# The down projection of a feed-forward layer as a two by two block product with seven multiplications

## The chip, the cores and the metric

The kernel is one program on one core of one Trainium2 chip. The metric is the device time of one execution in microseconds (us); the time given is the median over runs. TensorE is PE in the profile, VectorE is DVE, ScalarE is ACT, GpSimd is POOL and the queue that issues the loads is SP.

## The reference, cut to what matters

The reference computes two transformer blocks on 512 tokens of width 1024: a block with latent attention and a Fourier mixer, then a block with block-sparse attention and gated linear attention, which ends in a feed-forward layer with a hidden width of 4096. Everything is float32. The change is in this last layer alone:

```
# second_block, one layer; D_FF = 4 * D_MODEL = 4096
        n2 = rms_norm_2(h, norm2_g[layer])
        h = h + jnp.square(jax.nn.relu(n2 @ w_up[layer])) @ w_down[layer]
    return h
```

So there are two matrix products of 512 x 1024 x 4096, and the row norm of `h` comes ahead of the first.

## The kernel before

Each float32 product is made of three TensorE products: an operand x is split into a rounded part "hi" (type fp32r, written by ScalarE as a copy) and a rest "lo" = x - hi, and hi·hi, hi·lo and lo·hi are added up in PSUM (the function `three`). So each weight tile costs a load, a ScalarE copy (`split_hi`, L796) and a subtraction on GpSimd (`split_lo`, L686), and each activation tile costs a ScalarE copy and a VectorE subtraction.

The activations lie turned: features on the partitions, tokens along the free axis (`HT`, 8 chunks of 128 features x 512 tokens, holds the residual). A product with a tile of 128 output features (`product`, L2141) is 8 contraction chunks x 3 matmuls of 128 x 128 weights, with 512 tokens moving. Weight tiles of 128 x 1024 numbers (512 KB) go through two raw buffers and four hi and lo buffers. The row norm is not put on the input of the up projection. As relu and square pass a positive factor on, the result of the down projection is multiplied by rstd squared (`RS`).

The layer goes in four quarters of 1024 hidden features (`quarter(i)`, a hardware loop of three and one written out). In each quarter TensorE makes 8 up tiles and 8 down tiles: 2 x 8 x 24 matmuls. Behind an up tile ScalarE takes relu out of PSUM into `E` (L1399) and writes the square's hi part (L1402); VectorE squares `E` once more (L2104) and subtracts (L2106, `UL`). Behind a down tile VectorE multiplies PSUM by `RS` (L2115) and adds the result to `HT` (L2116). The order on each engine is the order of the code; engines wait for each other on semaphores only. At the end, the residual is turned back: 32 transposes of 128 x 128 on TensorE (L2791, 16 of them ahead of the last down tiles), copies out of PSUM, and eight stores of 256 KB.

## Time and profile before

| | |
|---|---|
| median of 3 runs | 1344.19 us (1341.53 to 1344.24) |
| profiled execution, span | 1339.6 us |
| PE busy | 1316.1 us, 98% of the span, 6739 matmuls |
| PE weight loads busy | 1098.7 us, 82% |
| DVE busy | 721.1 us, 54% |
| ACT busy | 606.3 us, 45% |
| POOL busy | 502.4 us, 38% |
| mean granted TensorE clock | 0.997 of full speed |

The profile is of one execution. The span runs from its first to its last instruction; its median of runs is 4.6 us above that span. Matmuls are pipelined and their ends are modelled, so a matmul shown as 389 ns long may follow the one before it by much less: the pace is read from how many start in a stretch of time.

### The profile page before, as it was taken

How to read it: one execution, taken by the hardware profiler on the slowest of the kernel's cores; microseconds unless marked ns; L12 is line 12 of the kernel's file. 1: busy time of each engine (PE TensorE's matmuls, PEld its weight loads, DVE VectorE, ACT ScalarE, POOL GpSimd, SP SyncE). 2: the span in 40 equal slices, each digit the busy share in tenths (PEclk: the TensorE clock that was granted, in tenths of full speed). 3: DMA queues.
4: the chain of work that ended last, by engine and by line, in shares of the span. 5: the costliest groups of instructions: out<-in, count | busy, mean ns of one | idle time of the engine just before them, and what ended most of it. 6: DMA issues, size and time to landing. Idle time of an engine off the chain costs nothing.

```text
span 1339.6 us, 17951 instructions
## 1 busy us (share of the span) xinstructions
PE 1316.1 (98%) x6739; PEld 1098.7 (82%) x6739; DVE 721.1 (54%) x1037; ACT 606.3 (45%) x1000; POOL 502.4 (38%) x235
## 2 busy tenths in 40 slices
PE   9999999999999999999999999999999999999998
PEld 4688788889888888877789889888888888888887
DVE  2795777765745338778647325316446253352442
ACT  5554677744433444756654534533343132232321
POOL 0243011146522494322234334344654444444441
PEclk9999999999999999999999999999999999999999
DMA  9962001176322152411223222233333333333331
GB/s 344 325 205 80 1 22 32 33 246 197 95 79 63 32 159 79 109 48 48 62 63 96 79 78 79 79 94 96 92 95 109 96 94 94 94 95 99 104 94 63
DMA packets 206471, 135.71 MB, mean 101 GB/s; under 512 B 10154, under 2 KB 187931, under 8 KB 206412
## 3 DMA queue, kind: packets, MB, share of 16 engines
q1 hardware_dynamic: 206210, 134.86, 33.3%
q8 instruction: 38, 0.62, 0.2%
q14 instruction: 21, 0.17, 0.0%
q10 hardware_dynamic: 202, 0.06, 0.0%
HBM read 130.18 MB, written 4.72 MB: 101 GB/s over the span
## 4 chain that ended last, share of the span: by engine, by line
PE 82%; DVE 6%; ACT 5%; DMA 3%; issue 2%; POOL 1%; SPq 0%; DVEq 0%; ACTq 0%; POOLq 0%
PE psum L2134 26%; PE psum L2136 25%; PE psum L2135 25%; DMA w_raw<-in_fno_w_in 1%; POOL w_lo L686 1%; DMA ada_w<-in_w_ada 1%; PE psum L2190 1%; PE psum L2344 1%; ACT w_hi L796 1%; DVE neg_max L1605 1%; DVE m_turned_lo L1888 1%; ACT probs L949 1%; PE psum L2334 0%; PE psum L2335 0%; ACT probs L944 0%
## 5 line engine op out<-in xcount | busy, mean ns | idle before, releaser
L686 POOL TENSOR_TENSOR w_lo<-w_raw,w_hi 128x1024 fp32r<-128x1024 f32 x180 | 440.6, 2451 | 671.1 <-ACT w_hi L796 543.6
L2134 PE MATMUL psum<-u_hi,w_hi 128*128 128x512 f32 (+1 forms) x968 | 368.3, 381 | 1.8 <-ACT gated L1326 1.6
L2135 PE MATMUL psum<-u_lo,w_hi 128*128 128x512 f32 (+1 forms) x968 | 362.1, 374 | 0.0
L2136 PE MATMUL psum<-u_hi,w_lo 128*128 128x512 f32 (+1 forms) x968 | 362.1, 374 | 0.0
L796 ACT ACTIVATE w_hi<-w_raw 128x1024 fp32r<-128x1024 f32 x180 | 189.5, 1057 | 200.1 <-PE psum L2136 155.6
L2134 PEld LDWEIGHTS psum<-u_hi,w_hi 128*128 128x128 f32 x968 | 182.6, 189 | 37.7 <-issue 2.3
L2136 PEld LDWEIGHTS psum<-u_hi,w_lo 128*128 128x128 f32 x968 | 182.4, 188 | 32.8
L2135 PEld LDWEIGHTS psum<-u_lo,w_hi 128*128 128x128 f32 x968 | 182.7, 189 | 30.6 <-issue 0.2
L2134 PE MATMUL psum<-y_hi,w_hi 128*128 128x512 f32 x416 | 162.4, 390 | 1.4 <-DVE y_lo L1896 1.4
L2136 PE MATMUL psum<-y_hi,w_lo 128*128 128x512 f32 x416 | 161.9, 389 | 0.0
L2135 PE MATMUL psum<-y_lo,w_hi 128*128 128x512 f32 x416 | 161.9, 389 | 0.0
L2134 PEld LDWEIGHTS psum<-y_hi,w_hi 128*128 128x128 f32 x416 | 78.1, 188 | 18.2 <-DVE y_lo L1896 1.8
L2135 PEld LDWEIGHTS psum<-y_lo,w_hi 128*128 128x128 f32 x416 | 78.1, 188 | 16.4 <-issue 0.2
L2136 PEld LDWEIGHTS psum<-y_hi,w_lo 128*128 128x128 f32 x416 | 78.1, 188 | 16.2
L2106 DVE TENSOR_TENSOR u_lo<-squares,u_hi 128x512 fp32r<-128x512 f32 x32 | 71.7, 2240 | 24.0 <-ACT u_hi L1402 23.9
L2115 DVE TENSOR_TENSOR ff_scaled<-psum,rstd 128x512 f32<-128x512 f32 x31 | 21.4, 692 | 114.6 <-PE psum L2136 114.6
L1399 ACT ACTIVATE stage<-psum 128x512 f32<-128x512 f32 x32 | 19.2, 599 | 101.6 <-PE psum L2136 97.4
L710 POOL TENSOR_TENSOR w_lo<-w_raw,w_hi 128x768 fp32r<-128x768 f32 x8 | 14.8, 1848 | 105.8 <-ACT w_hi L900 105.8
L2104 DVE TENSOR_TENSOR squares<-stage 128x512 f32<-128x512 f32 x32 | 25.9, 809 | 50.8 <-ACT stage L1399 50.1
L2134 PE MATMUL psum<-w_hi,u_hi 128*128 128x256 f32 x128 | 36.3, 284 | 0.6 <-DVE gv_lo L1996 0.6
L697 POOL TENSOR_TENSOR sq_sum<-sq_sum,squares 128x512 f32<-128x512 f32 x20 | 25.9, 1296 | 28.9 <-ACT squares L1110 12.5
L2135 PE MATMUL psum<-w_lo,u_hi 128*128 128x256 f32 x128 | 36.2, 283 | 0.0
(473 smaller groups left out, 2194.4 us busy)
## 6 DMA issues: line engine op xcount, KB each, us to landing
w_raw<-in_w_in SPq DMA_DIRECT2D x52, 512.0 KB, 3.8
w_raw<-in_w_up SPq DMA_DIRECT2D x32, 512.0 KB, 4.0
w_raw<-in_w_down SPq DMA_DIRECT2D x32, 512.0 KB, 3.6
ada_back<-in_w_ada SPq DMA_DIRECT2D x7, 2048.0 KB, 11.3
w_raw<-in_fno_w_in SPq DMA_DIRECT2D x16, 512.0 KB, 3.8
ada_w<-in_w_ada SPq DMA_DIRECT2D x3, 2048.0 KB, 14.3
w_raw<-in_mla_w_in SPq DMA_DIRECT2D x11, 512.0 KB, 5.3
w_raw<-in_mla_w_out SPq DMA_DIRECT2D x8, 512.0 KB, 3.8
```

The lines of the kernel that those rows point to most:

```text
L686: pool.tensor_tensor(WL[:, j, :], RAW[:, j % 2, :], f(WH[:, j, :]), ALU.subtract).then_inc(lo_done, 1)
L697: pool.tensor_tensor(ACC[:], ACC[:], SQ[:, slot, :], ALU.add).then_inc(norm["acc"], 1)
L710: pool.tensor_tensor(WL[:, h % 4, 0:768], RAW[:, h % 2, 0:768], f(WH[:, h % 4, 0:768]), ALU.subtract).then_inc(lo_done, 1)
L796: act.activation(WH[:, j, :], RAW[:, j % 2, :], ACT.Copy).then_inc(hi_done, 1)
L949: act.activation(PA[:, q % 2, :], PA[:, q % 2, :], ACT.Copy, scale=PSUM_[:, 2 + q % 2:3 + q % 2]).then_inc(s_scaled, 1)
L1399: act.activation(E[:, b % 2, :], bank(j), ACT.Relu).then_inc(f_r, 1)
L2104: link(v.tensor_tensor(SQ[:, b % 2, :], E[:, b % 2, :], E[:, b % 2, :], ALU.mult))
L2106: v.tensor_tensor(UL[:, b, :], SQ[:, b % 2, :], f(UH[:, b, :]), ALU.subtract).then_inc(f_ylo, 1)
L2115: link(v.tensor_tensor(FTMP[:, b % 2, :], bank(b % 4), RS[:], ALU.mult))
L2134: pe.matmul(out, ah, bh, start=first, stop=False)
L2135: pe.matmul(out, ah, bl, start=False, stop=False)
L2136: return pe.matmul(out, al, bh, start=False, stop=last)
```

## The change

The layer goes in eight phases of 512 hidden features instead of four quarters of 1024. In each phase the up projection makes 4 tiles as before (24 matmuls each). The down projection of a phase, (512 tokens x 512 hidden) times (512 hidden x 1024 outputs), is seen as a product of 2 x 2 blocks: tokens halved, hidden features halved, outputs halved. It is done with seven block products instead of eight (M1 to M7, in the order M1, M2, M6, M5, M7, M4, M3), from sums and differences of blocks:

- weight side, on blocks B11, B12, B21, B22 of 256 x 512: M5 = B12 - B11, M6 = B22 - (M5), M7 = B22 - B12, M4 = B21 - (M6); M1, M2 and M3 take B11, B21 and B22 as they are. These four differences are made by VectorE (`down_sum`, 128 x 1024 each).
- hidden side, on blocks a11, a12, a21, a22: M5 = a21 + a22, M6 = (M5) - a11, M7 = a11 - a21, M3 = a12 - (M6); M1, M2 and M4 take a11, a12 and a22. Four VectorE operations of 128 x 512 (`hidden_sum`).
- each of the seven pairs is split into hi and lo: weights by ScalarE (`down_hi`) and, for the rest, by GpSimd (M1, M7, M2, M3) or VectorE (M5, M6, M4); hidden sides by ScalarE (`hidden_hi`) and VectorE (`hidden_lo`).

A block product is 2 halves of tokens (p) x 2 contraction chunks x 3 matmuls. Now the hidden features are the stationary operand (128 x 128) and the weights move (512 columns), so the result has tokens on its partitions. The residual has therefore to lie that way too: TensorE turns it ahead of the layer's work (`turn_residual`, 8 groups of 4 transposes, among the first two up tiles), VectorE copies it to `ROWS`, and the 16 transposes and copies at the end of the kernel go, with those 16 ahead of them. The factor rstd squared becomes a number for each partition, so the add is one VectorE instruction (`add`, scalar_tensor_tensor out of PSUM). M1, M6 and M7 add up in the same two PSUM banks, with `add` instructions after each of the three; M5 and M3 share two more; M2 and M4 add up over all the phases in four banks of their own, and are added once, in the last phase. The scalar factor is computed on 128 x 4 numbers instead of 128 x 512. The down weights are loaded in blocks of 512 KB into two sets of buffers, not through the raw buffers.

The core of the diff (the removed lines stand in the listing above; renamed semaphores, the buffers' addresses, the stores and the code that the words above tell are left out, and indentation is shortened):

```diff
+M1, M2, M6, M5, M7, M4, M3 = range(7)
+POOL_LO, VECTOR_LO = (M1, M7, M2, M3), (M5, M6, M4)
...
+    return {M2: 4, M4: 6, M5: 2, M3: 2}.get(x, 0) + p
...
+    def down_set(n):
+        for k, x in ((B11, M1), (B12, M7), (B22, M3), (B21, M2)):
+            if n >= 2:
+                sp.wait_ge(f_mm, ff_no(n - 2, x))
+            down_block(n, k)
+    up_tile(0, 0)
+    up_tile(0, 1)
+    sp.wait_ge(x_e, KC)
+    down_set(0)
+    up_tile(0, 2)
+    up_tile(0, 3)
+    for n in range(1, PHASES):
+        for j in range(3):
+            up_tile(n, j)
+        if n == 1:
+            sp.wait_ge(out_t, 2 * TT)
+        down_set(n)
+        up_tile(n, 3)
...
+    def low(n, x):
+        pool.wait_ge(d_hi2, HI0 + 7 * n + x + 1)
+        pool.wait_ge(d_sum, SUMS0 + 4 * n + {M1: 1, M2: 4, M7: 3, M3: 3}[x])
+        pool.tensor_tensor(down_lo(n, x)[:], down_raw(n, x)[:], f(WDH[:, x, :, :]), ALU.subtract).then_inc(d_lop, 1)
+    for n in range(PHASES):
+        if n:
+            for j in range(1, HID):
+                up_lo(n, j)
+        up_lo(n + 1, 0)
+        for x in POOL_LO:
+            low(n, x)
...
+    def squared(n, j):
+        t = HID * n + j
+        act.wait_ge(tile_done, FF + t + 1)
+        act.activation(E[:, t % 2, :], bank(up_bank(n, j)), ACT.Relu).then_inc(f_r, 1)
+        act.wait_ge(f_r, t + 1)
+        if n and j == 0:
+            act.wait_ge(f_sum, 4 * n)
+            act.wait_ge(f_lo2, 7 * (n - 1) + 1)
+        act.activation(HF[:, j, :], E[:, t % 2, :], ACT.Square).then_inc(f_sq, 1)
...
+    def hidden_hi(n, x):
+        act.wait_ge(f_sq, HID * n + (2 if x == M1 else 4))
+        if x in (M6, M5, M7, M3):
+            act.wait_ge(f_sum, 4 * n + {M5: 1, M6: 2, M7: 3, M3: 4}[x])
...
+    def down_hi(n, x):
+        if n:
+            act.wait_ge(f_mm, ff_no(n - 1, x))
+        if x in (M1, M2, M3):
+            act.wait_ge(d_full[n % 2][{M1: B11, M2: B21, M3: B22}[x]], FULL0[n % 2][{M1: B11, M2: B21, M3: B22}[x]] + 16 * (n // 2 + 1))
+        else:
+            act.wait_ge(d_sum, SUMS0 + 4 * n + {M5: 1, M6: 2, M7: 3, M4: 4}[x])
+        act.activation(WDH[:, x, :, :], down_raw(n, x)[:], ACT.Copy).then_inc(d_hi2, 1)
+    squared(0, 0)
+    up_hi(1, 0)
+    for x in range(7):
+        down_hi(0, x)
+    for n in range(PHASES):
+        squared(n, 1)
+        hidden_hi(n, M1)
+        up_hi(n + 1, 1)
+        squared(n, 2)
+        up_hi(n + 1, 2)
+        squared(n, 3)
+        for x in range(1, 7):
+            hidden_hi(n, x)
+        up_hi(n + 1, 3)
+        if n < PHASES - 1:
+            squared(n + 1, 0)
+            up_hi(n + 2, 0)
+            for x in range(7):
+                down_hi(n + 1, x)
...
+    def down_sum(n, x):
...
+        a, b = {M5: (raw(B12), raw(B11)), M6: (raw(B22), WS[M5][:]), M7: (raw(B22), raw(B12)),
+                M4: (raw(B21), WS[M6][:])}[x]
+        v.tensor_tensor(down_raw(n, x)[:], a, b, ALU.subtract).then_inc(d_sum, 1)
...
+    def low(n, x):
+        v.wait_ge(d_hi2, HI0 + 7 * n + x + 1)
+        v.wait_ge(d_sum, SUMS0 + 4 * n + {M5: 2, M6: 4, M4: 4}[x])
+        v.tensor_tensor(down_lo(n, x)[:], down_raw(n, x)[:], f(WDH[:, x, :, :]), ALU.subtract).then_inc(d_lov, 1)
...
+    def hidden_sum(n, x):
+        v.wait_ge(f_sq, HID * n + 4)
+        if x == M6 or x == M3:
+            v.wait_ge(f_sum, 4 * n + {M6: 1, M3: 2}[x])
...
+        if x == M5:
+            ins = v.tensor_tensor(slot(M5), a21, a22, ALU.add)
...
+    def hidden_lo(n, x):
+        v.wait_ge(f_hi, 7 * n + x + 1)
+        if x in (M6, M5, M7, M3):
+            v.wait_ge(f_sum, 4 * n + 4)
+        src = {M1: a11, M2: a12, M4: a22}[x] if x in (M1, M2, M4) else HS[:, x, :, :]
+        v.tensor_tensor(HAL[:, x, :, :], src, f(HAH[:, x, :, :]), ALU.subtract).then_inc(f_lo2, 1)
...
+    def add(n, x, p, m, half):
+        v.wait_ge(f_mm, ff_no(n, x, p))
+        if n == 0 and x == M1 and p == 0:
+            v.wait_ge(r_copied, COPIED0 + 2 * TT)
+            v.wait_ge(c_rstd, RSTD0 + 3)
+        if counted[0]:
+            v.wait_ge(f_add, ADDED0 + counted[0])
+        cols = slice(half * T, (half + 1) * T)
+        v.scalar_tensor_tensor(ROWS[:, m, cols], bank(ff_bank(x, p)), RSC[:, m:m + 1], ROWS[:, m, cols], ALU.mult, ALU.add)\
+            .then_inc(f_add, 1)
+        counted[0] += 1
...
+    down_sum(0, M5)
+    down_sum(0, M6)
+    rows_copied(0)
+    down_sum(0, M7)
+    down_sum(0, M4)
+    low(0, M5)
+    low(0, M6)
+    low(0, M4)
+    rows_copied(4)
+    for n in range(PHASES):
+        nxt = n < PHASES - 1
+        hidden_lo(n, M1)
+        for x in (M5, M6, M7, M3):
+            hidden_sum(n, x)
+        for x in range(1, 7):
+            hidden_lo(n, x)
+        for p in range(2):
+            add(n, M1, p, p, 0)
+        if not nxt:
+            for p in range(2):
+                add(n, M2, p, p, 0)
+        for p in range(2):
+            add(n, M6, p, p, 1)
+        for p in range(2):
+            add(n, M5, p, p + 2, 1)
+        if nxt:
+            down_sum(n + 1, M5)
+            down_sum(n + 1, M6)
+        for p in range(2):
+            add(n, M7, p, p + 2, 0)
+            add(n, M7, p, p + 2, 1)
+        if nxt:
+            down_sum(n + 1, M7)
+            down_sum(n + 1, M4)
+        else:
+            for p in range(2):
+                add(n, M4, p, p + 2, 0)
+        for p in range(2):
+            add(n, M3, p, p, 1)
+        if nxt:
+            low(n + 1, M5)
+            low(n + 1, M6)
+            low(n + 1, M4)
...
+    def up(n, j):
+        if n and j == 0:
+            if n >= 2:
+                pe.wait_ge(f_add, ADDED0 + added(n - 2, M3))
+            else:
+                pe.wait_ge(f_r, 3)
+        elif n:
+            pe.wait_ge(f_add, ADDED0 + (added(n - 1, M7, j - 1) if j < 3 else added(n - 1, M3, 0)))
+        first = n == 0 and j == 0
+        product(FF + HID * n, None, YH, YL, ready=norm["lo"] if first else None, before=so_far(2, "lo"), out=up_bank(n, j), slot=j)
+    def turn_residual(g):
+        if g >= 4:
+            pe.wait_ge(r_copied, COPIED0 + g - 3)
+        m, half = g // 2, g % 2
+        for c in range(4):
+            mm = pe.transpose(bank(4 + g % 4, P, c * P), HT[:, 4 * half + c, m * P:(m + 1) * P], IDENT[:])
+        mm.then_inc(out_t, 1)
+    def down(n, x, p):
+        if p == 0:
+            if x in VECTOR_LO:
+                pe.wait_ge(d_lov, LOV0 + 3 * n + VECTOR_LO.index(x) + 1)
+            else:
+                pe.wait_ge(d_lop, LOP0 + 4 * n + POOL_LO.index(x) + 1)
+            pe.wait_ge(f_lo2, 7 * n + x + 1)
+        if x == M1:
+            pe.wait_ge(f_r, HID * n + p + (2 if n else 1))
+        elif x == M5:
+            pe.wait_ge(f_r, HID * n + 4 + p if n < PHASES - 1 else HID * PHASES)
+        elif x == M6:
+            pe.wait_ge(f_add, ADDED0 + added(n, M1, p))
+        elif x == M7:
+            pe.wait_ge(f_add, ADDED0 + added(n, M6, p))
+        elif x == M3:
+            pe.wait_ge(f_add, ADDED0 + added(n, M5, p))
+        elif n == 0:
+            pe.wait_ge(r_copied, COPIED0 + 2 * TT)
+        for k in range(2):
+            s = slice(p * P, (p + 1) * P)
+            first = k == 0 and (x == M1 or x == M5 or (n == 0 and x in (M2, M4)))
+            mm = three(bank(ff_bank(x, p)), HAH[:, x, k, s], HAL[:, x, k, s], WDH[:, x, k, :], down_lo(n, x)[:, k, :],
+                       first, k == 1, more=True)
+        mm.then_inc(f_mm, 1)
+    up(0, 0)
+    pe.wait_ge(norm["acc"], so_far(2, "acc") + KC + 2)
     for m in range(TT):
-        if m == 2:
-            pe.wait_ge(f_h, 4 * KC + 1)
-        turn_out(1, m, 3, 4)
+        mm = pe.matmul(bank(2, 2, 2 * m), ACC[:, m * P:(m + 1) * P], ONES[:, 0:2], start=True, stop=True)
+    mm.then_inc(c_ss, 1)
+    for g in range(4):
+        turn_residual(g)
+    up(0, 1)
+    for g in range(4, 2 * TT):
+        turn_residual(g)
+    pe.wait_ge(c_rstd, RSTD0 + 1)
+    for n in range(PHASES):
+        for j in range(2 if n == 0 else 1, HID):
+            up(n, j)
+        if n < PHASES - 1:
+            up(n + 1, 0)
+        for x in range(7):
+            for p in range(2):
+                down(n, x, p)
```

VectorE in the kernel before, at the end of the up tiles and the start of the down tiles of a quarter (`squares` and `u_lo` are `SQ` and `UL`, `stage` is `E`, `ff_scaled` is `FTMP`):

```order
L2104 TENSOR_TENSOR squares<-stage 128x512 [waits relu_done]
L2106 TENSOR_TENSOR u_lo<-squares,u_hi 128x512 [waits relu_sq_hi,vector_steps]
L2104 TENSOR_TENSOR squares<-stage 128x512 [waits relu_done]
L2106 TENSOR_TENSOR u_lo<-squares,u_hi 128x512 [waits relu_sq_hi,vector_steps]
L2115 TENSOR_TENSOR ff_scaled<-psum,rstd 128x512 [waits tile_done]
L2116 TENSOR_TENSOR residual<-ff_scaled,residual 128x512 [waits vector_steps]
```

VectorE in the changed kernel, a whole middle phase (`relu_squared` is `HF`, `hidden_lo` is `HAL`, `out_rows` is `ROWS`, `ff_products` counts finished block products):

```order
L2255 TENSOR_TENSOR hidden_lo<-relu_squared,hidden_hi 128x512 [waits hidden_hi]
L2240 TENSOR_TENSOR hidden_sum<-relu_squared 128x512 [waits relu_squared]
L2242 TENSOR_TENSOR hidden_sum<-hidden_sum,relu_squared 128x512 [waits hidden_sums,relu_squared]
L2244 TENSOR_TENSOR hidden_sum<-relu_squared 128x512 [waits relu_squared]
L2246 TENSOR_TENSOR hidden_sum<-relu_squared,hidden_sum 128x512 [waits hidden_sums,relu_squared]
L2255 TENSOR_TENSOR hidden_lo<-relu_squared,hidden_hi 128x512 [waits hidden_hi]
L2255 TENSOR_TENSOR hidden_lo<-hidden_sum,hidden_hi 128x512 [waits hidden_sums,hidden_hi] x3
L2255 TENSOR_TENSOR hidden_lo<-relu_squared,hidden_hi 128x512 [waits hidden_hi]
L2255 TENSOR_TENSOR hidden_lo<-hidden_sum,hidden_hi 128x512 [waits hidden_sums,hidden_hi]
L2268 SCALAR_TENSOR_TENSOR out_rows<-psum,row_rstd,out_rows 128x512 [waits ctx_scaled_then_ff_added,ff_products] x6
L2217 TENSOR_TENSOR down_sum_247<-down_set_232,down_set_231 128x1024 [waits x_loaded1_then_down1,x_loaded0_then_down0,ff_products]
L2217 TENSOR_TENSOR down_sum_248<-down_set_234,down_sum_247 128x1024 [waits cols_transposed_then_down_sums,ctx_loaded_then_down3,ff_products]
```

Behind these come four more `out_rows` adds, two more `down_sum` differences, two more adds and three `down_sum_lo` subtractions of 128 x 1024. Where VectorE had 32 such instructions in a quarter of 1024 hidden features, it has 30 in a phase of 512; and all the hidden features' instructions stand ahead of the adds.

GpSimd in the changed kernel, one middle phase (`w_lo` are the up weights, `down_lo` the down weights' rests):

```order
L762 TENSOR_TENSOR w_lo<-w_raw,w_hi 128x1024 [waits w_hi_done] x4
L862 TENSOR_TENSOR down_lo_set_243<-down_set_235,down_hi 128x1024 [waits cols_transposed_then_down_sums,mod0_done_then_down_hi]
L862 TENSOR_TENSOR down_lo_set_244<-down_set_236,down_hi 128x1024 [waits cols_transposed_then_down_sums,mod0_done_then_down_hi]
L862 TENSOR_TENSOR down_lo_set_245<-down_set_237,down_hi 128x1024 [waits cols_transposed_then_down_sums,mod0_done_then_down_hi]
L862 TENSOR_TENSOR down_lo_set_246<-down_set_238,down_hi 128x1024 [waits cols_transposed_then_down_sums,mod0_done_then_down_hi]
```

It had 16 of them in a quarter, one for each tile of 24 matmuls; it has 8 in a phase, four of them for down weights, and they now wait for the differences that VectorE makes.

ScalarE in the changed kernel, from the last up tile of a phase on:

```order
L1477 ACTIVATE stage<-psum 128x512 [waits tile_done]
L1482 ACTIVATE relu_squared<-stage 128x512 [waits relu_done]
L1494 ACTIVATE hidden_hi<-relu_squared 128x512 [waits relu_squared]
L1494 ACTIVATE hidden_hi<-hidden_sum 128x512 [waits hidden_sums,relu_squared] x3
L1494 ACTIVATE hidden_hi<-relu_squared 128x512 [waits relu_squared]
L1494 ACTIVATE hidden_hi<-hidden_sum 128x512 [waits hidden_sums,relu_squared]
L878 ACTIVATE w_hi<-w_raw 128x1024 [waits raw_full1]
L1477 ACTIVATE stage<-psum 128x512 [waits tile_done]
L1482 ACTIVATE relu_squared<-stage 128x512 [waits hidden_lo,hidden_sums,relu_done]
L878 ACTIVATE w_hi<-w_raw 128x1024 [waits raw_full0]
L1504 ACTIVATE down_hi<-down_set_231 128x1024 [waits x_loaded0_then_down0,ff_products]
```

Before, an up tile had one `stage`, one `w_hi` and one `u_hi` here; now the last up tile of a phase is followed by six more `hidden_hi`, and two `w_hi` with the next tile's relu and square stand between those and the seven `down_hi`.

## Rows read from the trace of the kernel before

**Rows 1.** The page's busy times: busy us (share of the span) and instructions.
```profile
PE 1316.1 (98%) x6739; PEld 1098.7 (82%) x6739; DVE 721.1 (54%) x1037; ACT 606.3 (45%) x1000; POOL 502.4 (38%) x235
```
**Rows 2.** Stretches of the layer: busy (instructions), granted clock, DMA share, GB/s.
```profile
1050.00:1100.00 50.00, 50.00 (x222) 41.40 (x221) 19.95 (x18) 14.57 (x19) 22.55 (x10) 1.00 0.32 94
```
**Rows 3.** ScalarE in order of time, behind two neighbouring tiles.
```profile
1303.77 1.06 ACT L796 ACTIVATE w_hi<-w_raw 128x1024 fp32r<-128x1024 f32 x1 [4.38 <-PE psum L2136]
1309.21 1.06 ACT L796 ACTIVATE w_hi<-w_raw 128x1024 fp32r<-128x1024 f32 x1 [4.38 <-PE psum L2136]
```
**Rows 4.** TensorE in order of time, two neighbours of 512 and 256 columns.
```profile
1319.66 0.39 PE L2136 MATMUL psum<-u_hi,w_lo 128*128 128x512 f32 x1
...
1331.77 0.28 PE L2134 MATMUL psum<-u_hi,w_hi 128*128 128x256 f32 x1
1331.89 0.28 PE L2135 MATMUL psum<-u_lo,w_hi 128*128 128x256 f32 x1
```
**Rows 5.** Groups by form, 870 to 1300 us: xcount, busy us, mean ns.
```profile
L796 ACT ACTIVATE w_hi<-w_raw 128x1024 fp32r<-128x1024 f32 x79 | 83.5, 1057 | 135.6 <-PE psum L2136 135.5
L2106 DVE TENSOR_TENSOR u_lo<-squares,u_hi 128x512 fp32r<-128x512 f32 x32 | 71.7, 2240 | 24.0 <-ACT u_hi L1402 23.9
L1402 ACT ACTIVATE u_hi<-stage 128x512 fp32r<-128x512 f32 x32 | 19.9, 621 | 0.0
L1399 ACT ACTIVATE stage<-psum 128x512 f32<-128x512 f32 x32 | 19.2, 599 | 101.6 <-PE psum L2136 97.4 <-DVE u_lo L2106 4.2
```
**Rows 6.** VectorE in order of time: start us, us [idle before, releaser].
```profile
1001.48 0.68 DVE L2104 TENSOR_TENSOR squares<-stage 128x512 f32<-128x512 f32 x1
1002.19 0.69 DVE L2106 TENSOR_TENSOR u_lo<-squares,u_hi 128x512 fp32r<-128x512 f32 x1
1002.80 0.69 DVE L2104 TENSOR_TENSOR squares<-stage 128x512 f32<-128x512 f32 x1
1003.82 2.48 DVE L2106 TENSOR_TENSOR u_lo<-squares,u_hi 128x512 fp32r<-128x512 f32 x1 [0.33 <-ACT u_hi L1402]
1006.22 2.88 DVE L2104 TENSOR_TENSOR squares<-stage 128x512 f32<-128x512 f32 x1
```
**Rows 7.** GpSimd in order of time, the same stretch.
```profile
1003.28 5.28 POOL L686 TENSOR_TENSOR w_lo<-w_raw,w_hi 128x1024 fp32r<-128x1024 f32 x2 [2.99 <-ACT w_hi L796]
1010.87 2.40 POOL L686 TENSOR_TENSOR w_lo<-w_raw,w_hi 128x1024 fp32r<-128x1024 f32 x1 [2.31 <-ACT w_hi L796]
```
**Rows 8.** VectorE with one operand in PSUM, around 402 us.
```profile
402.44 0.69 DVE L1766 TENSOR_TENSOR stage<-psum,gated 128x512 f32<-128x512 f32 x1 [0.19 <-PE psum L2136]
```
**Rows 9.** GpSimd around 402 us.
```profile
402.01 2.41 POOL L686 TENSOR_TENSOR w_lo<-w_raw,w_hi 128x1024 fp32r<-128x1024 f32 x1 [9.75 <-ACT w_hi L796]
```
**Rows 10.** Chain that ended last, in time: start us, us, what (front of the layer).
```profile
991.98 0.86 PE psum L2450 x2
```
**Rows 11.** The same chain at the end.
```profile
1320.06 1.75 PE psum L2791 x16
...
1333.01 1.54 PE psum L2791 x14
...
1335.27 0.60 DVEq L142
```
**Rows 12.** VectorE groups by form, whole span.
```profile
L1791 DVE SCALAR_TENSOR_TENSOR residual<-psum,ada_lat,residual 128x512 f32 x8 | 6.0, 752 | 10.9 <-PE psum L2136 10.9
L1452 DVE TENSOR_TENSOR ada_second_lo<-ada_w,ada_second_hi 128x1024 fp32r<-128x1024 f32 x4 | 4.6, 1220 | 6.9 <-ACT ada_second_hi L843 6.9
```
**Rows 13.** VectorE after a tile's last matmul.
```profile
1320.10 0.69 DVE L2115 TENSOR_TENSOR ff_scaled<-psum,rstd 128x512 f32<-128x512 f32 x1 [4.03 <-PE psum L2136]
```
**Rows 14.** ScalarE in order of time, 1001 to 1011 us.
```profile
1001.65 0.60 ACT L1399 ACTIVATE stage<-psum 128x512 f32<-128x512 f32 x1 [4.18 <-DVE u_lo L2106]
1002.15 1.05 ACT L796 ACTIVATE w_hi<-w_raw 128x1024 fp32r<-128x1024 f32 x1
...
1009.73 1.05 ACT L796 ACTIVATE w_hi<-w_raw 128x1024 fp32r<-128x1024 f32 x1
```

273 lines of the change are left out of this document (123 added, 150 removed).

## The prediction, made before the changed kernel was run

> **What bounds the kernel now.** First the page's busy times: TensorE is busy 1316.1 of 1339.6 us, VectorE 54% of the span and GpSimd 38% [rows 1]. Then the stretches of the layer: TensorE starts 222 matmuls in 50 us, is never idle, and its granted clock is 1.00 [rows 2]. Its pace is best read from what follows a tile: ScalarE's work behind two neighbouring tiles of 24 matmuls starts 5.44 us apart [rows 3], so a matmul of 512 columns costs 5.44 / 24 = 0.2267 us; those of 256 columns start 0.12 apart [rows 4]. The layer is bound by the number of TensorE's instructions, and a removed one is worth 0.2267 us until something else comes last. What could is VectorE or GpSimd, so I read their work in order of time.
>
> **The two exclude each other.** A VectorE subtraction of 128 x 512 with both operands in SBUF takes 0.69 us, but 2240 ns in the mean of the 32 `u_lo` [rows 5, 6]. One starts at 1003.82, behind the start of GpSimd's pair of subtractions (1003.28, 5.28 us for two of 2.40), and ends at 1006.30; the next starts at 1006.22 and ends at 1009.10, after the pair's second has ended at 1008.56 [rows 6, 7]. So one waits for the other's whole instruction, and where both have work queued they take turns: one of VectorE's gets in between two of GpSimd's, whose pair grew by 0.48. With one operand in PSUM VectorE does not wait: 0.69 us, wholly inside a GpSimd subtraction [rows 8, 9]. The Trainium skill ("SBUF — State Buffer", Who interferes with whom) has this as a rule: a VectorE instruction with two SBUF inputs contends with a GpSimd instruction that reads SBUF, the one issued first holds the port for its whole instruction and the other fully blocks. The trace agrees (2.48 instead of 0.69). It is the rule that speaks against this change, which gives VectorE more of just such instructions.
>
> **TensorE's sum.** The layer's first matmul starts two tiles ahead of the norm's sums: 991.98 [rows 10] - 2 x 5.44 = 981.1. The slot of its last one ends at 1333.0, where the last transposes begin [rows 11]. Between them stand 1512 x 0.2267 = 342.8, 48 halves x 0.12 = 5.8, the sums 0.86 and 16 transposes 1.75 [rows 10, 11]: 351.2 of 351.9, so next to nothing waits. Afterwards: 32 up tiles x 24 = 768, and 8 phases x 7 products x 2 x 2 x 3 = 672 for the down side. I price the latter alike, as shape and type are those of before (128 x 128 stationary, 512 moving); two of 256 columns, 0.24, would be the upper end: 8.9 more. 1440 x 0.2267 = 326.4. The sums become four matmuls with two moving columns, which no row shows: between nothing and 0.43 each (half of the 0.86), I take 0.12, the 256-column pace, 0.5 in all. 32 transposes ahead, at 1.75 for 16: 3.5. Together 330.4, to which the waits come.
>
> **A middle phase** is 4 x 5.44 + 7 x 2.72 = 40.8 us of TensorE. ScalarE has 11 x 1.06 (up and down weights) + 8 x 0.6 (relu, square) + 7 x 0.62 = 20.8 and room. GpSimd has 8 x 2.40 = 19.2. VectorE has 11 of 128 x 512 at 0.69 = 7.6, 7 of 128 x 1024 at 1.22 = 8.5, and 12 adds at 0.75 (as the `residual` out of PSUM) = 9.0 [rows 5, 6, 12]: 25.1. The part that excludes each other is 19.2 + 7.6 + 8.5 = 35.3 of 40.8. It fits, with little room, so the places matter.
>
> Let t = 0 be the slot's end of the last up tile of the phase. Another engine starts 0.21 later (1319.66 + 0.23 to 1320.10 [rows 4, 13]). ScalarE's relu and square are done at 1.5. VectorE's `hidden_sum` M5 starts at 1.6; at a pitch of 0.61, or 0.71 where one needs the one before [rows 6], M6 2.3, M7 2.9, M3 3.5. The `hidden_lo` follow: M2 4.1, M6 4.7, M5 5.4, M7 6.0, M4 6.6, M3 7.2. ScalarE meanwhile starts `hidden_hi` M6 at 3.2 (behind the second sum), goes on at 0.50 [rows 14], and makes the next up tile's hi part from 5.75 to 6.8. GpSimd's `w_lo` comes 0.09 behind it (1009.73 + 1.05 to 1010.87 [rows 7, 14]), at 6.9. That is 0.3 after M4 got in and 0.3 before M3 would: M3 stands until GpSimd is done at about 9.6 and ends at 10.2. The adds of M1, which read PSUM, stand behind it in VectorE's order: the first is done at 10.9, seen at 11.0. TensorE wants it for M6 at 5.44 + 2 x 2.72 = 10.9. A stall of 0.1 to 0.5; I take 0.3, in phases 1 to 6: 1.8.
>
> Is the rest in time? From t = 17 on VectorE has adds, four differences and three lo parts, and GpSimd four lo parts that need the differences: first difference at about 18 (behind the M5 adds), third at 23.3, GpSimd's M7, M2 and M3 from 25.8 on with VectorE's three in between (1.0 to 1.2 each), all done near 36. Then GpSimd's two `w_lo` of the up tiles, the later to 41.2; the next phase's sums want VectorE at 40.8 + 0.3 + 1.6 = 42.7. So 1.5 us are left over. The loads are of 512 KB as before; a down set's buffers come free with the products two phases back and are read 30 us later, so they hide.
>
> **First phase.** Nothing ahead of it covers the down weights' parts. From 988 on VectorE has 8 copies (5.5 us at 0.69) and 7 wide instructions (8.5), in turns with up to seven of GpSimd's (16.8). All in series would end at 1019; as the copies read PSUM and GpSimd's later ones stay behind, I get its sums from 1013.5 on, where the squares allow 1008.5. TensorE is at M2 at 981.1 + 0.5 + 3.5 + 5 x 5.44 + 2.7 = 1015.0, and its `hidden_lo` is there at 1016.9; the M1 add comes 0.4 to 3.5 after M6 wants it. Stall from 1 to 6, taken as 3.5.
>
> **Last phase.** No up tile covers it. `hidden_lo` M2 is seen at 4.9 and wanted at 2.7: 2.2. M6 wants the M1 add at 7.6; `hidden_lo` M3, with GpSimd at rest, ends at 7.9, the add is seen at 8.7: 1.1. Together 3.3.
>
> **Tail.** Before, 6.6 us from 1333.0 to 1339.6: transposes, a copy, and 4.33 from the copy's end at 1335.27 to the end [rows 11]. Afterwards 0.21, an add of 0.75 and the same 4.33: 5.3.
>
> **Sum.** 981.1 + 330.4 + 3.5 + 1.8 + 3.3 + 5.3 = 1325.4 for the profiled span, 14.2 less than 1339.6. The median of the runs stands 4.6 above that span (1344.19): 1330.0. So 96 matmuls fewer would be 21.8, and about 8.6 of it go into waits.
>
> **Rivals.** Late VectorE: the 1.5 us left over are used up because a change of turns costs more than I read off one pair; 0.2 more each, eight times a phase, is 1.6, the hidden sums then slip and the stall is 1.0 to 1.6 instead of 0.3. 6 x 1 = 6 more: 1336. For it speaks the small room, against it that VectorE catches up whenever TensorE stalls.
>
> GpSimd first: its `w_lo` comes ahead of M4. The margin of 0.3 us hangs on a chain of nine instructions on each side. M4 then waits from 6.6 to 9.3, gets in, and the second `w_lo`, ready at 9.0, goes ahead of M3, which ends at 12.9; the add is seen at 13.6, a stall of 2.8, 2.5 more than mine. 6 x 2.5 = 15: 1345, no change. By the Trainium skill's rule (same page and section) the order of issue alone decides this one.
>
> Slower, one behind the other: the adds do not contend, but stand in order behind a blocked instruction, so that VectorE and GpSimd never overlap. A phase then needs 19.2 + 25.1 = 44.3 us instead of 40.8, 3.5 x 7 = 24.5 in place of my 1.8: 1352.7. It decides once GpSimd always has work as VectorE starts one of the excluding kind. Against it: GpSimd waits for ScalarE and for the differences through much of a phase, and there the adds run beside nothing.
>
> Better than my sum: M3 gets in ahead of GpSimd and the first phase loses 1 only: 1330.0 - 1.8 - 2.5 = 1325.7.
>
> **Chances and range.** My sum, 1327 to 1333: 0.50. Late VectorE, 1333 to 1340: 0.20. GpSimd first: 0.15. One behind the other: 0.08. Better: 0.07. The range, 1326 to 1345, leaves out the fourth, half of the third and a little of the last: under 0.2. A measurement can tell 0.2% from no change, 2.7 us, so "same" is 1341.5 to 1346.9. Faster: the first two, the last, and a small part of the third, 0.79. Same: most of the third, 0.11. Slower: the fourth and what of the third has a longer first phase, 0.10.
>
> **What the profile would show.** If right: in each middle phase one `hidden_lo` of about 3 us, the seventh (M3), beside a `w_lo`; and TensorE's only wait, some tenths, at the first matmul of M6, for VectorE's add. Waits of 2 to 3 us there and two long `hidden_lo` would mean GpSimd came first; sums that start more than 1.6 behind the up tile mean a late VectorE; GpSimd and VectorE busy in turns through the whole phase, the slower rival. In the first phase a wait near 2 us at M2, in the last 2.2 at M2 and 1.1 at M6. I am wrong altogether if TensorE waits for loads, if the 84 down matmuls take more than 19.1 us without a wait, or if it waits at up tiles for banks that the M7 and M3 adds free.

## The result: 1323.84 us, 19.0 us less than before

| | before | after |
|---|---|---|
| median of the runs, us | 1342.86 (1340.14 to 1344.24, 4 runs) | 1323.84 (1321.94 to 1324.64, 4 runs) |
| profiled span, us | 1339.6 | 1322.3 |

The measured ratio is 0.9864, 95% interval 0.9847 to 0.9881 (the two medians alone give 0.9858). The forecast was 1330.0 us with a range from 1326: the direction and the bound were right, the gain was larger than forecast and the time fell below the range.

The page's busy times after, which answer to [rows 1]:

```profile
span 1322.3 us, 17724 instructions
PE 1294.4 (98%) x6625; PEld 1079.5 (82%) x6625; DVE 832.2 (63%) x1157; ACT 660.0 (50%) x1074; POOL 539.3 (41%) x235
```

TensorE lost 21.7 us of work, VectorE gained 111 us and GpSimd 37, and TensorE is as fully busy as before. The stretches after (busy and count for TensorE, its weight loads, VectorE, ScalarE, GpSimd; granted clock, DMA share, GB/s), beside [rows 2]:

```profile
1000.00:1020.00 20.00, 19.54 (x87) 15.87 (x86) 19.90 (x17) 11.95 (x19) 14.82 (x6) 1.00 0.48 156
1060.00:1101.00 41.00, 41.00 (x183) 33.95 (x182) 31.34 (x31) 19.89 (x27) 24.47 (x9) 1.00 0.35 103
```

A whole middle phase passes without idle time. All that TensorE waits for in the layer (us in total, times, the longest):

```profile
PE psum L2325 <- DVE hidden_lo L2255: 2.1, 1, 2.1
PE psum L2325 <- DVE out_rows L2268: 1.4, 2, 0.7
PE psum L2325 <- issue: 0.5, 1, 0.5
```

These are four waits: two in the first phase (at 1018.07 and 1021.78), two in the last (at 1301.52 and 1305.19), none in the phases between. The view counts idle time from a matmul's modelled end, 0.39 behind its start, though matmuls start 0.2267 apart. Counted by starts the four cost 0.70, 0.96, 2.29 and 0.91 us, the slower matmul behind each included: 4.9 in all.

The groups of the layer after (xcount, busy us, mean ns, idle before):

```profile
L862 POOL TENSOR_TENSOR down_lo_set<-down_set,down_hi 128x1024 fp32r<-128x1024 f32 x32 | 100.5, 3163 | 68.5 <-DVE down_sum L2217 45.2 <-ACT down_hi L1504 23.3
L2268 DVE SCALAR_TENSOR_TENSOR out_rows<-psum,row_rstd,out_rows 128x512 f32<-128x512 f32 x100 | 74.9, 749 | 39.7 <-PE psum L2327 35.0
L2223 DVE TENSOR_TENSOR down_sum_lo<-down_sum,down_hi 128x1024 fp32r<-128x1024 f32 x24 | 69.8, 2958 | 0.0
L2255 DVE TENSOR_TENSOR hidden_lo<-relu_squared,hidden_hi 128x512 fp32r<-128x512 f32 x24 | 31.8, 1326 | 0.0
L2255 DVE TENSOR_TENSOR hidden_lo<-hidden_sum,hidden_hi 128x512 fp32r<-128x512 f32 x32 | 20.6, 684 | 0.0
```

The adds cost 749 ns where 0.75 was taken from [rows 12]. The row to look at is the last: the lo parts of M3, M6, M5 and M7 take 684 ns in the mean of all 32. None was ever blocked, and the forecast had M3's blocked, to about 3 us, in every middle phase. The turns were taken elsewhere, by `down_sum_lo` (2958 instead of 1220) and `down_lo_set` (3163), where TensorE waits for neither.

VectorE in one middle phase; t = 0 of the forecast is 1092.58 here:

```profile
1094.09 0.69 DVE L2240 TENSOR_TENSOR hidden_sum<-relu_squared 128x512 f32<-128x512 f32 x1 [3.95 <-ACT relu_squared L1482]
...
1096.69 0.68 DVE L2255 TENSOR_TENSOR hidden_lo<-relu_squared,hidden_hi 128x512 fp32r<-128x512 f32 x1
1097.30 1.89 DVE L2255 TENSOR_TENSOR hidden_lo<-hidden_sum,hidden_hi 128x512 fp32r<-128x512 f32 x3
1099.10 0.69 DVE L2255 TENSOR_TENSOR hidden_lo<-relu_squared,hidden_hi 128x512 fp32r<-128x512 f32 x1
1099.70 0.69 DVE L2255 TENSOR_TENSOR hidden_lo<-hidden_sum,hidden_hi 128x512 fp32r<-128x512 f32 x1
1100.31 1.60 DVE L2268 SCALAR_TENSOR_TENSOR out_rows<-psum,row_rstd,out_rows 128x512 f32<-128x512 f32 x2
```

and GpSimd beside it:

```profile
1099.41 5.61 POOL L762 TENSOR_TENSOR w_lo<-w_raw,w_hi 128x1024 fp32r<-128x1024 f32 x2 [7.02 <-ACT w_hi L878]
```

The walk's times hold to 0.1 us: the first sum at 1.5 (forecast 1.6), M2's lo part at 4.1 (4.1), M4's at 6.5 (6.6), M3's at 7.1 (7.2), GpSimd at 6.8 (6.9). GpSimd's start stands 0.29 ahead of M3's, as forecast, and still M3 went first: the first of the two `w_lo` took 3.25 us instead of 2.40, so it stood for 0.85 us, to about the end of M3. All seven phases in which GpSimd has such work show this.

### The profile page after: what moved, and what is told of

It reads as the page before. It is cut to its first block, busy times and chain, and to the rows that moved or that the text cites. A ratio compares the mean times of both kernels' runs of the same rounds, so it can differ in the third digit from the quotient of the medians.

```text
span 1322.3 us, 17724 instructions
## 1 busy us (share of the span) xinstructions
PE 1294.4 (98%) x6625; PEld 1079.5 (82%) x6625; DVE 832.2 (63%) x1157; ACT 660.0 (50%) x1074; POOL 539.3 (41%) x235
## 4 chain that ended last, share of the span: by engine, by line
PE 79%; DVE 8%; ACT 5%; DMA 3%; issue 3%; POOL 1%; SPq 0%; DVEq 0%; ACTq 0%; POOLq 0%
PE psum L2325 25%; PE psum L2327 24%; PE psum L2326 24%; DMA ada_w<-in_w_ada 1%; DMA w_raw<-in_fno_w_in 1%; POOL w_lo L762 1%; PE psum L2383 1%; PE psum L2537 1%; ACT w_hi L878 1%; DVE hidden_lo L2255 1%; DVE neg_max L1714 1%; DVE m_turned_lo L1997 1%; DVE down_sum_lo L2223 1%; ACT probs L1031 1%; PE psum L2527 0%
## 5 line engine op out<-in xcount | busy, mean ns | idle before, releaser
L762 POOL TENSOR_TENSOR w_lo<-w_raw,w_hi 128x1024 fp32r<-128x1024 f32 x148 | 377.4, 2555 | 543.2 <-ACT w_hi L878 501.0
L2325 PE MATMUL psum<-u_hi,w_hi 128*128 128x512 f32 (+1 forms) x704 | 266.8, 379 | 1.9 <-ACT gated L1408 1.5
L2326 PE MATMUL psum<-u_lo,w_hi 128*128 128x512 f32 (+1 forms) x704 | 261.5, 371 | 0.0
L2327 PE MATMUL psum<-u_hi,w_lo 128*128 128x512 f32 (+1 forms) x704 | 261.5, 371 | 0.0
L2325 PEld LDWEIGHTS psum<-u_hi,w_hi 128*128 128x128 f32 x704 | 133.0, 189 | 26.8 <-issue 2.2
L862 POOL TENSOR_TENSOR down_lo_set<-down_set,down_hi 128x1024 fp32r<-128x1024 f32 x32 | 100.5, 3163 | 68.5 <-DVE down_sum L2217 45.2
L2268 DVE SCALAR_TENSOR_TENSOR out_rows<-psum,row_rstd,out_rows 128x512 f32<-128x512 f32 x100 | 74.9, 749 | 39.7 <-PE psum L2327 35.0
L2325 PE MATMUL psum<-down_hi,hidden_hi 128*128 128x512 f32 x224 | 87.5, 390 | 3.9 <-DVE hidden_lo L2255 2.1
L2327 PE MATMUL psum<-down_hi,hidden_lo 128*128 128x512 f32 x224 | 87.2, 389 | 0.0
L2223 DVE TENSOR_TENSOR down_sum_lo<-down_sum,down_hi 128x1024 fp32r<-128x1024 f32 x24 | 69.8, 2958 | 0.0
```

Of the source, the lines that this page charges most:

```text
L762: pool.tensor_tensor(WL[:, j, :], RAW[:, j % 2, :], f(WH[:, j, :]), ALU.subtract).then_inc(lo_done, 1)
L862: pool.tensor_tensor(down_lo(n, x)[:], down_raw(n, x)[:], f(WDH[:, x, :, :]), ALU.subtract).then_inc(d_lop, 1)
L2223: v.tensor_tensor(down_lo(n, x)[:], down_raw(n, x)[:], f(WDH[:, x, :, :]), ALU.subtract).then_inc(d_lov, 1)
L2268: v.scalar_tensor_tensor(ROWS[:, m, cols], bank(ff_bank(x, p)), RSC[:, m:m + 1], ROWS[:, m, cols], ALU.mult, ALU.add)\
L2325: pe.matmul(out, ah, bh, start=first, stop=False, skip_group_check=more)
L2326: pe.matmul(out, ah, bl, start=False, stop=False, skip_group_check=more)
```

## Experiments

Waits are TensorE's in the layer, as the view gives them. "Layer" is the time from the first up matmul's start to the last matmul's start, 335.5 us in the changed kernel's profile; it leaves out the work ahead of the layer, the same code in all runs, after which the layer began at 978.7 to 983.6 us in the profiles. One more thing moves it: TensorE's stop of 2.05 us in the last phase was followed by a lower granted clock in some profiles and not in others, and the layer of the unaltered changed kernel was 336.2 us in a second profile.

**GpSimd's low part two places earlier.** Which side comes first at M4 and M3 was the rival's question.

```diff
                 for x in range(1, 7):
+                    if x == M4:
+                        up_hi(n + 1, 3)
                     hidden_hi(n, x)
-                up_hi(n + 1, 3)
```

> ScalarE makes the next up tile's hi part two places earlier in each phase, so GpSimd's w_lo comes about 1.0 us earlier, at 5.8 after the last up tile's slot end, in the middle of VectorE's hidden_lo instructions and 0.7 ahead of M4. Theory 1 (VectorE's instructions that follow each other without a gap keep the port; GpSimd gets it only at a gap): every hidden_lo from M6 to M3 still takes 0.69 us, GpSimd's first w_lo of the pair is blocked until about 7.8 (some 2 us, recorded pair about 6.7 instead of 5.6), no wait of TensorE in middle phases, time within 1 us of the changed kernel (about 1324; ratio to before about 0.986). Theory 2 (first come, first served; M3 had slipped in only because GpSimd asks for the port some 0.3 us after its recorded start): GpSimd gets in at the end of M5 or M7, one or two hidden_lo take 2.4 to 3 us, the M1 add is late by 2.5 and TensorE waits about 1 to 3 us at M6 in each middle phase: 6 to 18 us more, 1330 to 1342.

Measured: 1342.91 us (median of 10 runs, 1323.5 to 1347.15), beside 1342.42 (13 runs) for the kernel before, measured with it; layer 359.7 in the profile, which is of the slowest of the ten. TensorE's waits, beside 0.4 at the start of the first phase's M2:

```profile
PE psum L2326 <- DVE out_rows L2269: 15.6, 7, 5.1
PE psum L2326 <- DVE hidden_lo L2256: 2.1, 1, 2.1
```

VectorE and then GpSimd in a middle phase:

```profile
1106.54 4.11 DVE L2256 TENSOR_TENSOR hidden_lo<-hidden_sum,hidden_hi 128x512 fp32r<-128x512 f32 x3
1110.57 0.68 DVE L2256 TENSOR_TENSOR hidden_lo<-relu_squared,hidden_hi 128x512 fp32r<-128x512 f32 x1
1111.18 2.87 DVE L2256 TENSOR_TENSOR hidden_lo<-hidden_sum,hidden_hi 128x512 fp32r<-128x512 f32 x1
```
```profile
1107.62 2.48 POOL L762 TENSOR_TENSOR w_lo<-w_raw,w_hi 128x1024 fp32r<-128x1024 f32 x1 [6.00 <-ACT w_hi L878]
1110.75 2.75 POOL L762 TENSOR_TENSOR w_lo<-w_raw,w_hi 128x1024 fp32r<-128x1024 f32 x1 [0.65 <-ACT w_hi L878]
```

Here GpSimd gets in ahead of M7, as the second theory had it. Its second `w_lo` comes 0.18 us behind M4's start and gets in ahead of M3. M3's lo part, blocked itself behind a blocked one, is ready 4.4 us late. That is the mechanism of the forecast's rival "GpSimd first", one instruction earlier in the row. TensorE's stop is 5.1 us in the first phase and 1.98 in each of five middle ones. But that is not all of the loss. TensorE behind such a stop, and the stretches there:

```profile
1114.86 0.75 PE L2326 MATMUL psum<-down_hi,hidden_hi 128*128 128x512 f32 x1 [1.98 <-DVE out_rows L2269]
1115.41 0.63 PE L2327 MATMUL psum<-down_sum_lo,hidden_hi 128*128 128x512 f32 x1
1115.84 0.63 PE L2328 MATMUL psum<-down_hi,hidden_lo 128*128 128x512 f32 x1
```
```profile
1115.00:1117.00 2.00, 2.00 (x5) 1.62 (x6) 0.56 (x1) 0.00 (x0) 0.00 (x0) 0.50 0.97 282
1117.00:1119.00 2.00, 2.00 (x7) 1.58 (x7) 0.75 (x1) 0.00 (x0) 0.00 (x0) 0.68 0.62 223
```

The granted clock is 0.50 (1.2 GHz) behind 1.98 us of idle time, matmuls start 0.43 apart instead of 0.2267, and from 1119 on it is 1.00 again. It fell like this behind five of the seven stops of 1.97 us or more (not at 1159.47 and 1324.59), and by starts the slower matmuls there cost 8.5 us together. So the waits grew from 4.0 to 18.1 us in the view, and the layer by 24.2. One of the ten runs took 1323.5 us, the changed kernel's time: in that one GpSimd seems to have been kept out, though no profile of it exists.

**An add ahead of M3's lo part.** "The port" stands for what a VectorE instruction with two SBUF operands and one of GpSimd's subtractions don't use at the same time, as the blocked rows above show. Does VectorE keep it through the row because its next instruction wants it too?

```diff
                 for x in range(1, 7):
+                    if x == M3:
+                        add(n, M1, 0, 0, 0)
                     hidden_lo(n, x)
-                for p in range(2):
-                    add(n, M1, p, p, 0)
+                add(n, M1, 1, 1, 0)
```

> VectorE's first M1 add, which reads PSUM, is put ahead of hidden_lo M3. It starts at about 7.1 after the last up tile's slot end and does not need the port, GpSimd has been waiting since 6.8. Theory 1 (GpSimd gets the port where VectorE's row of two-SBUF instructions has a gap): GpSimd starts at about 7.1, hidden_lo M3 is blocked until 9.5 and takes 2.0 to 2.5 us instead of 0.69 in each middle phase; TensorE does not wait, as M3 is wanted only 11 us later. The second M1 add then ends near 11.0 and is wanted at 12.2. Theory 2 (the recorded start of GpSimd is ahead of its request by 0.3): the same here. If hidden_lo M3 still took 0.69 us, both would be wrong and GpSimd's instruction would simply be slower to start. Time about that of the changed kernel.

Measured: 1326.02 us (one run); no waits between the first phase and the last; layer 337.0, the 1.5 us more being in those two. VectorE around M3:

```profile
1100.93 0.75 DVE L2268 SCALAR_TENSOR_TENSOR out_rows<-psum,row_rstd,out_rows 128x512 f32<-128x512 f32 x1
1101.59 2.24 DVE L2255 TENSOR_TENSOR hidden_lo<-hidden_sum,hidden_hi 128x512 fp32r<-128x512 f32 x1
```

GpSimd came at the same place (1100.64, 0.31 behind M4's start) and now got in, at M4's end; its pair takes 5.46 us, M3 is blocked, and M1's first add, out of the way, is in time. All seven phases show it. One instruction that reads PSUM let GpSimd in where the row without it had kept it out.

**VectorE given more work.** Nothing reads these sums of two SBUF operands; 4 of them a phase, then 10.

```diff
                     low(n + 1, M4)
+                    v.wait_ge(f_add, ADDED0 + counted[0])
+                    for _ in range(4):
+                        link(v.tensor_tensor(SPARE[:], ROWS[:, 0, 0:T], ROWS[:, 0, T:2 * T], ALU.add))
```

> Behind the lo parts of the down projection's weights, at the end of each phase but the last, VectorE does 4 more 128x512 sums of two SBUF operands into a spare place (0.6 to 0.7 us each, about 2.6 us in a phase of 40.8). Nothing reads them. Theory 1 (VectorE's work in a phase has room that ends about 1.7 us before the next relu squared is ready, and some 2 us more behind it, before M1's addition is wanted): they fill the room, TensorE waits no more than 0.5 us a phase, and the time is 1324 to 1327 us. Theory 2 (the chain of VectorE, late by any added work, is what now bounds the middle phases): 6 phases by 2.6 us, 1339 us.

> The same with 10 such sums, about 6.5 us in a phase. Theory 1 (room of about 1.7 us ahead of the sums and 2 us more behind): the sums start 4 to 5 us late, M2's lo part is 2.5 to 3 us late for TensorE in each of 6 phases, which is 15 to 18 us, and the granted clock falls behind each such stop and adds about half as much: 1340 to 1352 us. Theory 2 (VectorE at 63% busy has room enough in the mean): the time stays under 1327 us.

Measured: 1321.28 us with 4 (4 runs), 1341.1 with 10 (10 runs, ratio 0.9995, 0.9986 to 1.0004), beside 1322.78 for the changed kernel measured again with them (ratio 0.9853, 0.9838 to 0.9868); layers 335.5 and 355.7. With 4, two of the four sums were blocked (2.88 and 2.77 us) and the hidden sums started 0.9 us later in every middle phase than without them (1092.23 against 1091.30, with ScalarE's square at the same time in both); TensorE did not wait for it. With 10, VectorE and its first sum of a phase, and TensorE's waits:

```profile
1085.89 11.51 DVE L2322 TENSOR_TENSOR spare<-out_rows 128x512 f32<-128x512 f32 x10
1097.43 0.69 DVE L2256 TENSOR_TENSOR hidden_lo<-relu_squared,hidden_hi 128x512 fp32r<-128x512 f32 x1
1098.04 0.68 DVE L2241 TENSOR_TENSOR hidden_sum<-relu_squared 128x512 f32<-128x512 f32 x1
```
```profile
PE psum L2329 <- issue: 11.6, 8, 2.5
PE psum L2329 <- DVE out_rows L2269: 4.8, 7, 0.7
PE psum L2329 <- DVE hidden_lo L2256: 1.5, 6, 0.3
```

VectorE's room is real: between 4 and 10 such instructions a phase, more than the 1.5 us that the forecast counted as left over. The rival "Late VectorE" was not near, though its mechanism exists.

**Is TensorE's count of matmuls still the bound?** The lo·hi term of M7 is left out, 32 matmuls, so the output lacks that term.

```diff
+                    if x == M7:
+                        pe.matmul(bank(ff_bank(x, p)), HAH[:, x, k, s], WDH[:, x, k, :], start=first, stop=False, ...)
+                        mm = pe.matmul(bank(ff_bank(x, p)), HAH[:, x, k, s], down_lo(n, x)[:, k, :], start=False, stop=k == 1, ...)
+                        continue
                     mm = three(...)
```

> The lo part of the hidden side of M7 is left out of its product: 4 matmuls in each of 8 phases, 32 in all, are not issued. Theory (TensorE is still what bounds the layer in its middle phases, VectorE and GpSimd have room): 32 x 0.2267 = 7.3 us less, 1316.6, and still no waits in middle phases. Rival (VectorE and GpSimd together are just as long as a phase): less than 3 us less, and TensorE waits at M6 or M3.

Measured: 1315.56 us (1314.65 to 1316.56), ratio 0.9796 (0.9772 to 0.9819); layer 328.9, 6.6 us less. In this profile, other than in the changed kernel's, the lower clock followed the last phase's stop, which cost 0.7 us; without it the layer is 7.3 us shorter, and 32 x 0.2267 is 7.3. So it is still the bound.

**The tail.** The last four stores wait for the last add.

```diff
-                store(p + 2, 0, last + 12 + p + 1)
+                store(p + 2, 0, last + 16)
             for p in range(2):
-                store(p, 1, last + 14 + p + 1)
+                store(p, 1, last + 16)
```

> The last four stores of 256 KB all wait for the last add. Theory (the tail of the changed kernel is short because its stores are spread: 2.5 us from the last add's end to the end of the span, against 3.7 from the last copy before, when four stores were issued within some 2 us): the tail grows to 3.5 to 4.5 us, so 1 to 2 us more in the span. Rival (a store's latency does not depend on how many are under way, before's tail was long for its last copy alone): 2.5 as now, plus some 0.1 of issue each.

Measured: 1324.33 us (1321.45 to 1325.12), ratio 0.9855 (0.983 to 0.988). The profile decides this one; its span is 1323.3 and its last VectorE instruction

```profile
1318.05 0.75 DVE L2268 SCALAR_TENSOR_TENSOR out_rows<-psum,row_rstd,out_rows 128x512 f32<-128x512 f32 x1 [0.61 <-PE psum L2327]
```

so 4.5 us from its end to the program's. In the changed kernel it is 2.5:

```profile
1319.08 0.75 DVE L2268 SCALAR_TENSOR_TENSOR out_rows<-psum,row_rstd,out_rows 128x512 f32<-128x512 f32 x1 [0.61 <-PE psum L2327]
```

**The last phase in another order**: M1, M2, M4, M6, M5, M7, M3 (M4 needs no sum), and the lo parts of M2 and M4 between the sums.

```diff
+                else:
+                    hidden_sum(n, M5)
+                    hidden_lo(n, M2)
+                    hidden_sum(n, M6)
+                    hidden_lo(n, M4)
+                    hidden_sum(n, M7)
+                    hidden_sum(n, M3)
+                    for x in (M6, M5, M7, M3):
+                        hidden_lo(n, x)
```

> Only the last phase is put in another order: its products run M1, M2, M4, M6, M5, M7, M3 instead of M1, M2, M6, M5, M7, M4, M3, and VectorE takes the lo parts of M2 and M4, which need no sum, between the sums (M5's sum, M2's lo part, M6's sum, M4's lo part, then M7's and M3's sums and the other lo parts). In the changed kernel TensorE waits 2.1 us for M2's lo part and 0.7 us at M6 there. Theory 1 (the last phase's waits are VectorE's queue, and the order sets them): M2's lo part then ends about 2.2 us after the last up tile's slot instead of 4.1, under the 1.8 us of M1's matmuls by a hair's breadth; M6's is wanted 5.4 us after the tile and is ready at about 5.3. The waits fall from 2.8 to at most 1.0 us, and the time from 1323.8 to about 1322 us (1321 to 1323). Theory 2 (the waits in the last phase are the way from the last up tile through ScalarE's square and hi parts, which the order of VectorE doesn't touch): waits stay at 2 to 3 us and the time within 1 us of the changed kernel's.

> The changed kernel once more, unaltered, on the chip of the other kernels of this call, so that small differences can be read. Both theories: 1323.8 us (1322 to 1325), ratio to the kernel before 0.986.

Measured: 1321.39 us (1318.71 to 1322.86), ratio 0.9843 (0.9828 to 0.9858), beside 1322.78 and 0.9853 for the changed kernel: the intervals overlap, the profiles differ. What the view still shows of waits in the layer, both in the first phase:

```profile
PE psum L2343 <- DVE out_rows L2276: 0.7, 1, 0.7
PE psum L2343 <- issue: 0.5, 1, 0.5
```

The last phase now loses 0.6 us by starts instead of 3.2, and TensorE ends 2.6 us earlier. But at the end VectorE has a row of adds that it can't clear as fast:

```profile
1309.77 6.73 DVE L2276 SCALAR_TENSOR_TENSOR out_rows<-psum,row_rstd,out_rows 128x512 f32<-128x512 f32 x8 [0.61 <-PE psum L2345]
```

Its last add starts 2.3 us behind TensorE's last matmul (0.4 in the changed kernel), and counted from the layer's start it is 0.7 us earlier than in the changed kernel's first profile, 1.4 than in its second. Theory 1 held for the waits; much of the gain went into VectorE's adds. It may be the best version by about 1 us, which the runs don't show.

**Where the port changes hands.** Six kernels move GpSimd's start by tenths of a microsecond: one place earlier instead of two, or ScalarE activations of 16 or 72 columns into a spare place (nothing reads them) ahead of that hi part.

```diff
+                if n < PHASES - 1:
+                    for r in range(2):
+                        act.activation(SPARE[:, 32 * n + 16 * r:32 * n + 16 * r + 16], IDENT[:, 0:16], ACT.Copy)
                 up_hi(n + 1, 3)
```

> ScalarE takes the hi part of the next up tile's last block one place earlier, ahead of the hi part of M3, so that GpSimd's first low part of the row of lo parts is ready to start about 0.5 us earlier than in the changed kernel and 0.7 us later than with two places: about 0.4 us after VectorE began M7's lo part, 0.2 us ahead of M4's, with M4's and M3's lo parts still to come. Theory 1 (which side gets the SBUF port is set by where in a running VectorE instruction GpSimd's comes: 0.18 and 0.47 us behind its start let GpSimd in, 0.31 us did not): 0.4 us lies between a case that let it in and one that didn't, and if it gets in, M4's or M3's lo part is late by 2.2 us, TensorE waits 0 to 1 us (M4) and 2 us (M3) a phase, 1328 to 1343 us; if it doesn't, M3 gets blocked at most and the time is 1321 to 1324 us. Theory 2 (VectorE keeps the port while it has work queued, and only a change of operands lets GpSimd in): no lo part is blocked and the time is that of the changed kernel.

> One activation of 16 columns into a spare place stands ahead of the hi part of the next up tile's last block on ScalarE; nothing reads it. GpSimd's low part becomes ready about 0.1 to 0.25 us later: 0.4 to 0.55 us behind the start of M4's lo part instead of 0.31. Theory 1 (the place within the running instruction decides): like the 0.47 us of the first experiment GpSimd gets the port ahead of M3's lo part, which then takes 2.9 us instead of 0.69, and TensorE waits about 2 us a phase: about 1340 us. Theory 2 (what decides is how many such instructions VectorE still has; with one left it keeps the port): M3's lo part takes 0.69 us and the time is 1322 to 1325 us.

> The same with two such activations: GpSimd's low part 0.2 to 0.5 us later than in the changed kernel, 0.5 to 0.8 us behind the start of M4's lo part, that is around the start of M3's. Theory 1 (place within the running instruction): if it falls below 0.2 us behind M3's start, the next instruction needs no SBUF port twice and nothing is late: 1322 to 1325 us; if it falls before M3's start, 1340 us. Theory 2 (one instruction left, VectorE keeps the port): 1322 to 1325 us in either case.

> As with one small activation ahead of the hi part of the next up tile's last block, but of 72 columns: GpSimd's low part becomes ready about 0.16 us later than in the changed kernel, 0.46 to 0.49 us behind the start of M4's lo part, the very place at which it got the port in the first experiment (0.47). Theory 1 (the place within the running instruction decides, in a narrow window about 0.47): M3's lo part takes 2.9 us and TensorE waits some 2 us in each of 7 phases, 1335 to 1343 us. Theory 2 (how far the row of lo parts has still to go decides: with M4 and M3 or M3 alone left VectorE keeps the port): M3's lo part takes 0.69 us, 1321 to 1325 us.

> The first experiment (the next up tile's last hi part two places earlier) with one activation of 16 columns ahead of it on ScalarE: GpSimd's low part comes about 0.1 us later than there, about 0.57 us behind the start of M5's lo part, 0.03 us ahead of M7's. Theory 1 (a narrow window about 0.47 us): outside the window, VectorE keeps the port, no lo part is blocked, 1321 to 1325 us. Theory 2 (three instructions left in the row, GpSimd gets in): M7's or M4's lo part takes 2.3 to 2.9 us, 1335 to 1345 us.

> The same with two such activations: GpSimd's low part about 0.2 us later than in the first experiment, about 0.07 us behind the start of M7's lo part. Theory 1 (narrow window): VectorE keeps the port, 1321 to 1325 us. Theory 2 (instructions left in the row: M4 and M3, as in the experiment with one place, where VectorE kept it): also kept, 1321 to 1325 us; if GpSimd gets in here too, both fall and 1330 to 1345 us follows.

| GpSimd's start behind that of VectorE's running instruction | still to come | time, us | layer, us | who goes first |
|---|---|---|---|---|
| 0.31 (changed kernel) | M3 | 1323.84 | 335.5 | VectorE |
| 0.42 | M3 | 1323.81 | 335.6 | VectorE |
| 0.46 (72 columns) | M3 | 1320.69 | 336.2 | VectorE |
| 0.52 | M3 | 1324.15 | 336.2 | VectorE |
| 0.39 (one place) | M4, M3 | 1322.18 | 336.2 | VectorE |
| 0.58 (two places, 16 columns) | M7, M4, M3 | 1321.48 | 336.3 | VectorE, three times |
| 0.47 (two places) | M7, M4, M3 | 1342.91 | 359.7 | GpSimd |
| 0.18 (two places, its second `w_lo`) | M3 | the same | the same | GpSimd |
| 0.08 (two places, twice 16) | M4, M3 | 1335.62 | 350.1 | GpSimd in three phases, VectorE in four |

The times are of one run each but for the changed kernel and one place (4 runs) and two places (10). The last column is read from how long GpSimd's first `w_lo` took. With two places and 16 columns:

```profile
1095.17 6.55 POOL L763 TENSOR_TENSOR w_lo<-w_raw,w_hi 128x1024 fp32r<-128x1024 f32 x2 [6.08 <-ACT w_hi L879]
```

The last kernel's two answers, first GpSimd let in and then GpSimd kept out:

```profile
1101.74 2.86 POOL L763 TENSOR_TENSOR w_lo<-w_raw,w_hi 128x1024 fp32r<-128x1024 f32 x1 [6.19 <-ACT w_hi L879]
```
```profile
1060.94 6.45 POOL L763 TENSOR_TENSOR w_lo<-w_raw,w_hi 128x1024 fp32r<-128x1024 f32 x2 [6.21 <-ACT w_hi L879]
```

Both theories fell. It isn't the number left (two left: kept once, let in at times), and it isn't a place that can be read to 0.01 us: 0.46 kept GpSimd out in all phases, 0.47 let it in, and in the last kernel it came 0.081 us behind M7's start in phases of either outcome. What the runs do show of this row of hidden parts: in six kernels GpSimd stood until the row ended; in two it got in between, in all phases or in some; and where both then had work, they took turns, which is the dear case.

It is no rule for every closed row. In the kernel before, GpSimd came five times with a weight's lo part into a running VectorE instruction with two SBUF operands that had another right behind it (342.07, 350.06, 357.79, 521.31, 699.73), and went next each time. Two of them, VectorE's rows and then GpSimd's; the second `stage` takes 2.76 us where the one ahead took 0.75, and four scans of 1.22 take 8.88:

```profile
520.92 0.69 DVE L1816 TENSOR_TENSOR u_lo<-stage,u_hi 128x512 fp32r<-128x512 f32 x1
521.64 2.76 DVE L1812 SCALAR_TENSOR_TENSOR stage<-residual,mul_ctx,rstd 128x512 f32<-128x512 f32 x1
...
699.15 8.88 DVE L1960 TENSOR_TENSOR_SCAN decay_sum<-chunk_starts,log_decay 128x512 f32<-128x512 f32 x4
```
```profile
521.31 2.55 POOL L686 TENSOR_TENSOR w_lo<-w_raw,w_hi 128x1024 fp32r<-128x1024 f32 x1 [4.42 <-ACT w_hi L796]
...
699.73 6.11 POOL L686 TENSOR_TENSOR w_lo<-w_raw,w_hi 128x1024 fp32r<-128x1024 f32 x2 [11.50 <-ACT w_hi L796]
```

In the changed kernel's first phase too GpSimd came 0.12 us into a row of three `down_sum_lo` and got in behind the first; the three take 7.92 us:

```profile
999.46 7.92 DVE L2223 TENSOR_TENSOR down_sum_lo<-down_sum,down_hi 128x1024 fp32r<-128x1024 f32 x3
999.58 10.07 POOL L862 TENSOR_TENSOR down_lo_set<-down_set,down_hi 128x1024 fp32r<-128x1024 f32 x3 [2.25 <-DVE down_sum L2217]
```

What picks the outcome stays open.

## Why the prediction came out as it did

- **Bound, pace, count: right.** 1440 matmuls at 0.2267 held; by starts the layer is 326.4 + 4.9 of waits + 4.4 of sums and transposes = 335.7, and 335.5 + 0.2 was measured. Stationary hidden parts and moving weights cost what any 512-column matmul did.
- **Sums and transposes: 0.4 too small.** The sums are eight matmuls, not four (988.57 to 989.38, 0.81 for 0.5), and the second matmul behind each row of transposes starts 0.09 late (991.08 to 991.40).
- **Middle phases: the step that failed.** "That is 0.3 after M4 got in and 0.3 before M3 would: M3 stands until GpSimd is done at about 9.6." The clock times were right, the conclusion was not. Forecast 1.8 us, measured 0. Taking turns was right once one side is blocked; that GpSimd would be the first to go, I took from one pair [rows 6, 7]. There it came at 1003.28, 0.47 us into VectorE's instruction of 1002.80, and got in at that one's end, where VectorE's next was not ready and started only after 0.33 us of idle time. The five cases above, with VectorE's next right behind, would have said the same. The case "Better" named it and got 0.07. The Trainium skill ("SBUF — State Buffer", Who interferes with whom) has the one issued first hold the port. By the recorded starts that would be GpSimd ahead of M3, and it was not; whether a recorded start is the moment of issue no run here shows.
- **First phase: forecast 3.5, measured 1.7** by starts. The step that was off is "I get its sums from 1013.5 on". That is 32.4 us behind the layer's first matmul; the first sum began 29.4 behind it (983.1 to 1012.48), and of the hidden side's instructions only it (2.88 us) and M1's lo part were blocked; from M6's sum on the row ran unblocked. So M2's lo part was 0.6 us late instead of 1.9, and M1's add cost 0.96.
- **Last phase: forecast 3.3, measured 3.2** (2.29 at M2, 0.91 at M6).
- **Tail: forecast 5.3, measured 3.4** from the last slot's end. The 4.33 [rows 11] is counted from 1335.27, where VectorE's last copy but one ended. The last ended at 1335.87, 3.7 us before the end, and four stores were issued from 1335.09 on, within 1.79 us. Now only the last of eight stores waits for the last add, and 2.5 us are left behind it; with the last four put together it was 4.5. The two copies:

```profile
1334.58 1.29 DVE L2127 COPY out_rows<-psum 128x512 f32<-128x512 f32 x2 [0.64 <-PE psum L2791]
```

- **From span to median: forecast 4.6, measured 1.5.** The 4.6 was the distance of one profiled execution from the median of three runs; with the fourth run it is 3.3. In 36 further executions of the kernel before, the time stands 2.1 to 3.4 us above the same execution's span, 2.4 in the mean, and in the changed kernel's four 1.8. So about 0.6 of the 3.1 us goes with the kernel, for a reason that no run shows; the rest is which execution was profiled. On the other side the work ahead of the layer ran 2.0 us longer in the profile after.

Together, from 1330.0: waits -3.7, sums and transposes +0.4, tail -1.9, start +2.0, offset -3.1 gives 1323.7; 1323.84 was measured. The middle phases alone would leave the sum at 1328.2, inside the range; below 1326 it came only with the first phase, the tail and the offset, in spite of the start. Without the offset and the start the layer and tail gained 19.3 us where 14.2 was forecast.

**The chances.** "GpSimd first" got 0.15 at 1345. It was one rearrangement away, and in three phases of the last kernel above it came just at its place, ahead of M4. That the first experiment measured 1342.91, near 1345, is luck: 15 us more than the forecast were priced, all of it waits in six phases, and 19.1 more than the changed kernel were measured, with a third of the layer's loss due to the clock. That it decides over 20 us here was seen in kind; that the outcome was mostly the good one was not.

## What to carry to other kernels

Who goes first at a shared port can't be taken from a few pairs in a trace: five cases of the same kind had GpSimd first, and in this row VectorE was. Price both outcomes, since a tenth of a microsecond on a third engine can decide 20 us of the program (1342.91 us, and 1321.48 in one run with a small activation more). Where it matters, look for an order in which the costly outcome costs nothing: with an add that reads PSUM ahead of M3's lo part, GpSimd got in in every phase and no middle phase waited, at 1326.02 us in one run. Take a tail from what is issued last, not whole from a tail of another shape, and compare a forecast made from one profiled execution with that execution, its place among the runs being an error of its own.

## What the runs showed that was not expected

- A row of VectorE instructions with two SBUF operands can keep GpSimd out for three instructions on end (a first `w_lo` of 4.19 us instead of 2.40), and at one offset (0.08 us) the outcome differs between phases of one execution, 1335.62 us against 1321.48 for the kernel with one small activation less.
- Stops of TensorE of the same length met different clocks. Behind 1.98 us of idle time in the first experiment the granted clock fell to 0.50 for 3 to 4 us in four middle phases and stayed at full pace in the fifth (1159.47). The drop costs about 1.6 us a stop where it comes, nearly as much again as the stop. The changed kernel itself did both behind the 2.05 us of its last phase. The stretch from there to the end, in its first profile and in its second:

```profile
1300.00:1323.00 23.00, 16.85 (x72) 13.36 (x72) 16.30 (x24) 2.38 (x5) 0.00 (x0) 1.00 0.25 92
1300.00:1323.00 23.00, 16.94 (x68) 13.46 (x67) 13.52 (x19) 0.00 (x0) 0.00 (x0) 0.89 0.25 92
```
